# Last feed-forward: five of 33 weight units multiplied whole as float32, the others split one unit further ahead

**Profile.** The page is one execution under the profiler, slowest core; times in us unless marked ns, Lnnn a source line. Parts: engine busy times, 40 slices in busy tenths (PEclk is TensorE's granted clock), DMA queues, the critical chain, the costliest instruction groups (busy, mean ns, idle before and its releaser), DMA issues.

```text
span 863.6 us, 19482 instructions; the slowest of 8 cores (859.3 to 863.6 us)
## 1 busy us (share of the span) xinstructions
PE 816.8 (95%) x6222; PEld 790.0 (91%) x6222; DVE 578.4 (67%) x1073; ACT 518.2 (60%) x1050; POOL 246.4 (29%) x414
## 2 busy tenths in 40 slices
PE   1999999999999979999999999999999898998997
PEld 1999999999998879999999999999999688998985
DVE  2988877623848832598887798887626354149996
ACT  4656554425768823577666577665437474249995
POOL 2311112203746630131121221112225235014760
PEclk9999999999999979999999999999999899999999
DMA  8997446946744446897558998557998458789991
GB/s 263 341 346 250 165 158 220 313 176 218 255 148 173 173 148 246 295 299 265 193 190 272 332 303 285 183 190 252 326 328 291 148 201 289 276 288 318 343 347 52
DMA packets 33468, 212.81 MB, mean 246 GB/s; under 512 B 5076, under 2 KB 5464, under 8 KB 11992
## 3 DMA queue, kind: packets, MB, share of 16 engines
q1 hardware_dynamic: 32480, 211.16, 72.8%
q10 hardware_dynamic: 888, 0.40, 0.2%
HBM read 210.92 MB, written 0.26 MB: 245 GB/s over the span
## 4 chain that ended last, share of the span: by engine, by line
PE 78%; ACT 8%; DVE 5%; issue 5%; DMA 1%; POOL 1%; ACTq 0%; DVEq 0%; SPq 0%; POOLq 0%
PE po L821 25%; PE po L859 16%; PE pscore L859 11%; PE po L861 7%; PE ptr L859 5%; PE pscore L861 5%; ACT whi L539 4%; DVE wlo L1098 2%; PE ptr L861 2%; PE po L908 2%; DMA wts<-in_full 1%; PE pscore L828 1%; POOL acc L459 1%; ACT tapped L680 1%; ACT ev L548 1%
## 5 line engine op out<-in xcount | busy, mean ns | idle before, releaser
L1098 DVE TENSOR_TENSOR wlo<-wts,whi 128x2048 fp32r<-128x2048 f32 (+1 forms) x143 | 295.1, 2066 | 67.7 <-ACT whi L539 67.4
L539 ACT ACTIVATE whi<-wts 128x2048 fp32r<-128x2048 f32 (+1 forms) x143 | 247.6, 1733 | 83.4 <-PE po L821 29.2
L821 PE MATMUL po<-xg,wts 128*128 128x128 f32 (+3 forms) x1280 | 167.4, 292 | 0.0
L486 POOL TENSOR_TENSOR hf<-sg,gu 128x144 f32<-128x144 f32 (+2 forms) x88 | 92.1, 1047 | 259.7 <-ACT sg L592 259.7
L821 PEld LDWEIGHTS po<-xg,wts 128*128 128x128 f32 x1280 | 163.5, 194 | 1.6 <-issue 0.4
L859 PE MATMUL po<-xw,whi 128*128 128x288 f32 (+1 forms) x536 | 146.8, 355 | 18.3 <-DVE wlo L1098 17.8
L472 POOL TENSOR_TENSOR cv<-cv,tapped 128x174 f32<-128x174 f32 (+1 forms) x240 | 97.9, 445 | 112.1 <-ACT tapped L680 111.6
L861 PE MATMUL po<-xw,wlo 128*128 128x144 f32 (+1 forms) x536 | 129.3, 241 | 0.0
L859 PEld LDWEIGHTS po<-xw,whi 128*128 128x128 f32 x536 | 102.3, 191 | 18.8 <-issue 18.4
L861 PEld LDWEIGHTS po<-xw,wlo 128*128 128x128 f32 x536 | 104.0, 194 | 0.0
L859 PE MATMUL pscore<-xw,whi 128*128 128x288 f32 (+1 forms) x352 | 95.0, 351 | 1.8 <-DVE wlo L1098 1.4
(11 more groups left out here) (191 smaller groups left out, 1407.7 us busy)
## 6 DMA issues: line engine op xcount, KB each, us to landing
wts<-in_full SPq DMA_DIRECT2D x159, 1024.0 KB, 6.8
wts<-in_halves_w SPq DMA_DIRECT2D x48, 704.0 KB, 4.4
more_wts<-in_full SPq DMA_DIRECT2D x8, 1024.0 KB, 7.8
resid<-in_x SPq DMA_DIRECT2D x2, 416.0 KB, 7.1
prm<-in_params SPq DMA_DIRECT2D x1, 312.0 KB, 3.3
out<-resid SPq DMA_DIRECT2D x4, 64.0 KB, 1.7
kswap<-kn ACTq DMA_DIRECT2D x2, 104.0 KB, 7.6
kswap<-kn ACTq DMA_DIRECT2D x2, 72.0 KB, 6.3
```

The costliest lines, as they stand in the source:

```text
L486: tt(dst, sg[:, n % 2, 0:w], gu[:, n % 2, 1, 0:w], ALU.mult).then_inc(h_done, 1)
L539: func(whi[:, s % SPLIT_SLOTS, 0:w.blocks, :], weights(u)[:, 0:w.blocks, :], ACT.Copy).then_inc(hi_done, 1)
L821: ins = mm(dst, weights(u)[:, b, :], operand[:, k, c], start=begin and n == 0, stop=last and n == len(blocks) - 1, skip_group_check=True)
L1098: tt(wlo[:, s, 0:n, :], weights(u)[:, 0:n, :], whi[:, s, 0:n, :].bitcast(F32), ALU.subtract)\
```

**Timings so far.**

- time, median of 3 runs: 864.31 us (864.23 to 866.52)
- profiled execution: its time / its span: 865.16 us / 863.6 us
- spans of the 8 cores: 859.3 to 863.6 us
- busy in the span: TensorE, VectorE, ScalarE, GpSimd: 95%, 67%, 60%, 29%
- HBM read: 210.92 MB, 245 GB/s over the span
- last feed-forward: first product / last product of a weight unit ends: 773.1 us / 858.1 us

**Reference program.**

```python
def rms_norm(x, g):
    xf = x.astype(jnp.float32)
    y = xf * lax.rsqrt(jnp.mean(xf * xf, axis=-1, keepdims=True) + EPS)
    return (y * g.astype(jnp.float32)).astype(x.dtype)

def swiglu(h, w_in, w_out):
    gu = h @ w_in
    gate, up = gu[..., :D_FF], gu[..., D_FF:]
    return (jax.nn.silu(gate) * up) @ w_out
...
    for i in range(DEPTH):
        h_res = h_res + 0.5 * swiglu(rms_norm(h_res, ffn1_norm[i]), ffn1_w_in[i], ffn1_w_out[i])
        ...
        h_res = h_res + 0.5 * swiglu(rms_norm(h_res, ffn2_norm[i]), ffn2_w_in[i], ffn2_w_out[i])
    return h_res[:, N_META:]
```

**Modification.** Four of the 22 `in` units (2, 8, 14 and 20) and one of the 11 `last` units (the sixth, unit 27 of the stage) are not split. TensorE multiplies them as float32 straight from the weight buffer, one product in place of the `whi` and `wlo` pair, with the operand read as float32; the buffer is then refilled when the products are done. The other 28 units are split two split units ahead, so three units ahead where a whole one lies between. The index `t` of a unit in the stage no longer comes from its place among the split units; the rest of the diff follows from that.

```diff
@@ -133,17 +133,20 @@
 
 UNITS = list_units()
 UNIT_OF = {(w.kind, w.at, w.i, w.part): u for u, w in enumerate(UNITS)}
-SPLIT_UNITS = [u for u, w in enumerate(UNITS) if w.kind in ("in", "out", "last")]
+FIRST_OF_LAST = UNIT_OF["in", LAST, 0, 0]
+
+
+PLAIN = [UNIT_OF["in", LAST, t, 0] for t in (2, 8, 14, 20)] + [UNIT_OF["last", LAST, KF // 4, 0]]
+SPLIT_UNITS = [u for u, w in enumerate(UNITS) if w.kind in ("in", "out", "last") and u not in PLAIN]
 SPLIT_NORMS = [3 * l + n for l in range(DEPTH) for n in (0, 2)]
 SPLIT_OF = {u: s for s, u in enumerate(SPLIT_UNITS)}
 
-SPLIT_AT = {u - AHEAD: u for u in SPLIT_UNITS}
+SPLIT_AT = {(SPLIT_UNITS[s - AHEAD] if u >= FIRST_OF_LAST + AHEAD else u - AHEAD): u for s, u in enumerate(SPLIT_UNITS)}
 for _l in range(DEPTH):
     for _n in range(AHEAD):
         _u = UNIT_OF["in", 2 * _l + 1, 0, 0] + _n
         SPLIT_AT[UNIT_OF["merge", _l, _n, 0]] = SPLIT_AT.pop(_u - AHEAD)
 SPLIT_LATE = (UNIT_OF["out", 1, KD - 1, 1],)
-LAST0 = SPLIT_OF[UNIT_OF["in", LAST, 0, 0]]
 
 
 MORE_AFTER = (UNIT_OF["out", LAST - 1, KD - 1, 1], UNIT_OF["gate", DEPTH - 1, KD - 1, 0])
@@ -490,7 +493,7 @@
             for u, w in enumerate(UNITS):
                 kind, at, i = w.kind, w.at, w.i
                 if kind in ("in", "last") and at == LAST:
-                    t = SPLIT_OF[u] - LAST0
+                    t = u - FIRST_OF_LAST
                     if 2 <= t <= KF + 1:
                         gated(at, t - 2)
                 elif kind == "in":
@@ -822,8 +825,12 @@
                              stop=last and n == len(blocks) - 1, skip_group_check=True)
                 return ins
 
-            def by_token(dst, operand, k, s, cut, begin, last):
-
+            def by_token(dst, operand, k, u, cut, begin, last):
+
+                if u in PLAIN:
+                    return mm(dst, operand[:, k, 0:P].bitcast(F32), cut(weights(u)), start=begin, stop=last,
+                              skip_group_check=True)
+                s = SPLIT_OF[u]
                 for part, wt in enumerate((whi, wlo)):
                     ins = mm(dst, operand[:, k, 0:P], cut(wt[:, s % SPLIT_SLOTS, :, :]), start=begin and part == 0,
                              stop=last and part == 1, skip_group_check=True)
@@ -866,15 +873,18 @@
 
             def split_unit(u, w):
 
-                s, i = SPLIT_OF[u], w.i
-                pe.wait_ge(lo_done, s + 1)
+                i = w.i
+                if u in PLAIN:
+                    pe.wait_ge(w_in[SLOT_OF[u]], 16 * USE_OF[u])
+                else:
+                    pe.wait_ge(lo_done, SPLIT_OF[u] + 1)
                 if w.kind == "in":
                     if i >= 2:
                         pe.wait_ge(ev_done, i - 1)
                     for k in range(KD):
                         if i == 0:
                             pe.wait_ge(x_ready, norm_of(w) * KD + k + 1)
-                        ins = by_token(pscore[:, i % 2, 0:2 * P], xs, k, s,
+                        ins = by_token(pscore[:, i % 2, 0:2 * P], xs, k, u,
                                        lambda wt: wt[:, 2 * k:2 * k + 2, :].rearrange("p t n -> p (t n)"), k == 0, k == KD - 1)
                     ins.then_inc(used, 1)
                     if i == 0:
@@ -888,7 +898,7 @@
                     pe.wait_ge(hs_ready, LAST * KF + k + 1)
                     for half in range(2):
                         b = k % 2 * KD + half * KD // 2
-                        ins = by_token((ptr, pov)[half][:, :], hs, k, s,
+                        ins = by_token((ptr, pov)[half][:, :], hs, k, u,
                                        lambda wt: wt[:, b:b + KD // 2, :].rearrange("p m n -> p (m n)"), k == 0, k == KF - 1)
                 ins.then_inc(used, 1)
                 if i == 0:
@@ -1028,7 +1038,7 @@
             pe.wait_ge(heads_done, 4)
             for u, w in enumerate(UNITS):
                 kind, at, i = w.kind, w.at, w.i
-                if u in SPLIT_OF:
+                if u in SPLIT_OF or u >= FIRST_OF_LAST:
                     (split_unit if at == LAST else wide_unit)(u, w)
                     continue
                 pe.wait_ge(taken, GROUP_BEFORE[u] + 1)
@@ -1280,8 +1290,8 @@
                             split_lo(SPLIT_AT[u])
                     elif i:
                         x_tile(next_norm(kind, at), i - 1)
-                elif u in SPLIT_OF:
-                    t = SPLIT_OF[u] - LAST0
+                elif u >= FIRST_OF_LAST:
+                    t = u - FIRST_OF_LAST
                     if t == 0:
                         inverse(("norm", norm_of(w)), width(NORM_COLS[norm_of(w)]))
                     if 1 <= t <= KF:
```

**Outcome.** Run time went up by 0.54%.

The changed kernel takes 870.07 us (median of 4 runs, 869.82 to 870.27) against 865.22 us for the kernel before on the same chip (864.23 to 866.52). The ratio is 1.0054, with a 95% interval of 1.0041 to 1.0067: slower by 4.85 us between the medians. The range of the prediction ended at 868.2. In some runs the cores of a die are held at a lower clock and take longer; only undisturbed runs are compared.

What follows compares the result with a forecast made beforehand. VectorE and ScalarE were taken to set the last feed-forward's pace, with TensorE nearly full. About 3 us lost up to the `last` units, less about 1 us given back there, made 2 us slower: 866.4 us, range 862.6 to 868.2.

Steps and rivals of the forecast that it cites:

- VectorE and ScalarE set the pace, and TensorE has hardly any slack: Last feed-forward: splits cost VectorE 2.29 and ScalarE 1.91 us; TensorE has some 0.1 us of slack per unit.
- A whole unit costs TensorE 1.55 us more: Last feed-forward: a whole `in` unit takes TensorE 3.95 us with the fold, a split one 2.40; 7.8 us for five.
- Each group of six loses 0.7 to 1 us, 3 us in all up to the `last` units: Six `in` units with one whole take TensorE 15.95 us where six took about 15.2, with small waits left.
- Among the `last` units the spared splits give back about 1 us: VectorE sets the pace there, 2.24 us a unit against TensorE's about 1.9, so spared splits give back about 1 us.
- The strongest way to the other side: TensorE's 3 us idle at stage start and waits among `last` units vanish: 861.6 us; faster by over 0.3% given 0.18.
- The outcome held likeliest: Whole kernel: time within 0.3% of the kernel before, chance 0.42; slower by over 0.3% was given 0.40.

Runs made afterwards that it cites:

- the relief alone: Changed kernel with unit 27 split again and units 2, 8, 14, 20 multiplied by the split halves of the unit ahead, no added products: 865.55 us, ratio 0.9997.

**Why the prediction was wrong.**

**The main cause of the measured slowdown is TensorE's added work.** The change acts in the last feed-forward, 33 units of weights; its length was measured inside each core, 84.85 us before. Multiplying a unit whole takes TensorE 3.51 us where its split halves took 1.98. With these products alone added, all 33 splits and their order left as before, the last feed-forward took 90.8 us and the kernel 871.73 us instead of 865.5. With the five splits dropped as well, in the order of before, it took 88.25: they gave back only 2.5 us. Issuing splits one unit further ahead, as the changed kernel does, then cost 0.58 us (88.83), and with it came a fall of TensorE's clock on six cores, 1.15 us more. So 84.85 + 5.93 - 2.53 + 0.58 = 88.83 us, and 89.97 with the fall: 5.1 us longer on the core that set the span. The kernel became 4.85 us slower, 870.07 against 865.22.

Point by point:

- *VectorE and ScalarE set the pace, and TensorE has hardly any slack.* Right. In 15.38 us of six `in` units before, VectorE was busy for all of it, ScalarE for 15.30 and TensorE for 15.16; in the same six units after (16.38 us) TensorE was busy for 16.11 and the two others for 13.4 and 13.1.
- *A whole unit costs TensorE 1.55 us more.* Right: 1.53. The estimate of 0.44 us for a float32 product of 256 columns, from the mixer's products of 128, gave 3.5 us for eight, and 3.51 was measured. Of the 7.7 us that TensorE got in all (four times 1.53, and 1.6 for the `last` unit), 5.9 lengthened the stage when the products were added alone; the rest went into its pauses. The Trainium skill, "FP8 and Floating Point Precision", section "TensorE Precision Notes", gives true float32 as four passes through the array; the trace agrees roughly: eight products in 3.51 us make 0.110 us for each of 32 such passes, and the sixteen products of a split unit took 1.98 us, 0.124 each.
- *Each group of six loses 0.7 to 1 us, 3 us in all up to the `last` units.* The total is right where the clock held: the first `last` unit began at 62.3 us of the stage instead of 59.2. It came about otherwise, and so partly by luck: the two full groups lost 1.0 and 1.25 us, the units from 20 on another 0.95, and the eight units up to unit 8, of which unit 2 is whole, gained 0.2.
- *Among the `last` units the spared splits give back about 1 us.* This step failed. That part takes 26.5 us after and 25.6 before, 0.95 longer instead of 1 shorter. With only the whole unit there split again, the stage was 0.68 us shorter, 88.15 where the clock held; the other 0.27 stays unexplained. The error was to let VectorE's time alone decide: TensorE's extra 1.6 us and the three slots for split weights limit that part too. While TensorE works on the whole unit, the three slots fill and are not given free. The three units behind it run without a wait. But ScalarE had to wait for a slot, 3.34 us, before it could split the next, and TensorE waits for that split, 1.04 us. From the timelines of ScalarE, VectorE and TensorE after the change:

```profile
853.22 3.73 ACT L542 ACTIVATE whi<-wts 128x2048 fp32r<-128x2048 f32 x2 [3.34 <-PE pov L835]
...
855.24 4.49 DVE L1108 TENSOR_TENSOR wlo<-wts,whi 128x2048 fp32r<-128x2048 f32 x2 [2.95 <-ACT whi L542]
...
857.78 0.47 PE L835 MATMUL ptr<-whi,hs 128*128 128x512 f32 x1 [1.04 <-DVE wlo L1108]
```

- *The clock was left out of the sum.* This step failed too, worth 1.15 us on six of eight cores. The clock fell to 1.2 GHz for 3.4 us after TensorE had paused 0.29 and then 1.50 us. With unit 2 split again, or with the order put back, the pause was mostly 1.15 or 1.29 us and all cores stayed at 1.00 there.
- *The strongest way to the other side was that all of TensorE's waits vanish, 861.6 us.* They did not: of 3.2 us of pauses at the stage's start 1.8 stayed. With four splits spared and no products added, the stage took 84.3 us where the clock held, only 0.56 less than before. ScalarE issues the next split behind the sums of the unit that is not split, so the time freed is spent in front of those sums. In the changed kernel the wait for the sums of the four whole units came to 10.6 us, where it was 5.2 with the products added and all splits kept; from the list of ScalarE's waits (us, times, longest):

```profile
ACT ev L551 <- PE pscore L831: 10.6, 4, 3.1
```

With the measured terms the sum is 3.1 + 0.95 + 1.15 = 5.2 us instead of 3 - 1 = 2. The direction was right, the size less than half. The outcome held likeliest, within 0.3%, did not come, and the measured time lay 1.9 us above the range. Of the 3.7 us between the forecast and the measured time, 0.9 is the kernel before, which stands at 865.22 us over four runs and not at the 864.31 of three.

What stays open is how much of the fall reaches the kernel's time. The stage shows its 1.15 us plainly, but the kernel without the fall (unit 2 split) took 870.44 us, since the cores enter the stage about 4 us apart. More split slots were not tried, so that they would let the freed time be used is not shown.

**What to carry to other kernels.**

When several engines are nearly full at once, work moved off the one that sets the pace comes back only up to the slack of the next, and most of what is put on that next engine is paid, here 5.9 of 7.7 us; add its bare work per group first. Time freed on an engine is worth something only if its program and its buffers let it run ahead: here ScalarE, which starts every split, stood in front of a wait for the unit's own sums, and 11.4 us of freed VectorE time brought 2.5. When only one stage changes, measure the stage within each core, as the scatter of what comes before it is larger than the effect.

**What the runs showed of the hardware.**

- The clock's fall went with a difference of some tenths of a microsecond in a pause of TensorE, though not with that alone. At the same place, none of 32 cores fell with a pause of 1.00 to 1.32 us (the kernel before, unit 2 split again, the order put back twice). One of 8 fell with 1.46 to 1.63 us, the one with 1.63 (the products alone added). And 19 of 24 fell with 1.50 to 1.65 us about 2 us behind another pause, of 0.26 to 1.15 us (the changed kernel, its `last` unit split again, the relief alone). The same program fell on some cores and not on others.
- In the last feed-forward the levels seen are 1.00 and 0.50 of 2.4 GHz, with 0.86 and 0.78 only in stretches that hold both. The Trainium skill, "TensorE: Matmul & The Clock Gate", section "What's actually happening", calls the level binary; these stretches agree, but another trace does not. On the chip where the kernel before took 887.5 us, every core's clock stood at 0.81 for 34 to 146 us in all, ahead of this stage. One such stretch, in which TensorE was busy throughout, from the first run with the order put back, core 3 (length, then TensorE, its weight loads, VectorE, ScalarE, GpSimd, the granted clock, the DMA share and GB/s):

```profile
229.00:249.00 20.00, 20.00 (x119) 18.61 (x118) 14.44 (x45) 16.64 (x41) 18.04 (x35) 0.81 0.67 236
```

- Where the clock does not fall, the length of the stage repeats within 0.13 us over 85 to 91 us on the cores of a run, although each moves 335 to 350 GB/s at a DMA share of 0.99 to 1.02 (796 to 828 us, before and after).
